# Weight parts loaded inside the value phase, and another pace for the row gathers, in a two-layer encoder with product-key experts

**Profiler page.** One profiled execution on the slowest core, in us unless ns is written; L12 is line 12 of the kernel. 1 busy time (PEld: TensorE's weight loads), 2 busy tenths in 40 slices (PEclk: granted clock), 3 DMA queues, 4 the chain that ended last, 5 costly groups with the idle time before them and its releaser, 6 DMA issues.

```text
span 1598.2 us, 32148 instructions
## 1 busy us (share of the span) xinstructions
PE 1574.4 (99%) x11496; PEld 1539.6 (96%) x11496; DVE 1059.7 (66%) x2523; ACT 548.5 (34%) x1442; POOL 671.3 (42%) x552
## 2 busy tenths in 40 slices
PE   7999999999999999999999999999999999999998
PEld 6888999999999999999978889999999999999998
DVE  4784789688888544443467847996888884444444
ACT  5686521655554000000067754126555530000000
POOL 6616604554555333323175175135445563333321
PEclk9999999999999999999999999999999999999999
DMA  9026289899999999999961252989999999999996
GB/s 358 8 106 264 93 300 339 316 410 409 409 409 410 409 410 406 409 405 408 404 233 66 97 234 68 355 313 365 409 410 409 409 409 409 409 410 409 403 409 248
DMA packets 141941, 525.75 MB, mean 329 GB/s; under 512 B 16160, under 2 KB 19744, under 8 KB 139424
## 3 DMA queue, kind: packets, MB, share of 16 engines
q1 hardware_dynamic: 86336, 322.57, 51.5%
q0 software_dynamic: 55520, 202.14, 32.3%
HBM read 523.60 MB, written 1.05 MB: 328 GB/s over the span
## 4 chain that ended last, share of the span: by engine, by line
PE 92%; DVE 3%; ACT 3%; issue 1%; POOL 1%; DMA 0%; SPq 0%; DVEq 0%; ACTq 0%; POOLq 0%
PE ps L604 91%; PE ps L601 2%; DMA x<-in_x 0%; POOL wl L572 0%; DVE grid L1423 0%; DVE negmax L1427 0%; ACT grid L297 0%; ACT grid L984 0%; ACT wh L1020 0%; ACT grid L1083 0%; ACT fhl L1006 0%; ACT grid L970 0%; DVE x L1485 0%; POOL wl L566 0%; ACT wh L1136 0%
## 5 line engine op out<-in xcount | busy, mean ns | idle before, releaser
L604 PE MATMUL ps<-grid,nat 128*128 128x160 f32 (+1 forms) x3712 | 520.5, 299 | 0.0
L604 PE MATMUL ps<-grid,ring 128*128 128x160 f32 (+1 forms) x3712 | 520.3, 299 | 0.0
L604 PEld LDWEIGHTS ps<-grid,nat 128*128 128x128 f32 x3712 | 508.6, 190 | 0.0
L604 PEld LDWEIGHTS ps<-grid,ring 128*128 128x128 f32 x3712 | 508.6, 190 | 0.0
L1714 DVE SCALAR_TENSOR_TENSOR grid<-grid,amount 128x1024 f32<-128x1024 f32 x96 | 123.4, 1285 | 153.3 <-DMA grid<-in_peer_v,lists 153.3
L1714 DVE SCALAR_TENSOR_TENSOR grid<-gath_a,amount,grid 128x1024 f32<-128x1024 f32 x94 | 120.7, 1284 | 145.0 <-DMA gath_a<-in_peer_v,lists 144.8
L586 POOL DMA_INDIRECT gath_a<-in_u_rows,lists x96 | 130.1, 1356 | 178.9 <-DVE dots L1683 124.1
L566 POOL TENSOR_TENSOR wl<-grid,wh 128x512 fp32r<-128x512 f32 (+2 forms) x128 | 142.1, 1142 | 145.1 <-ACT wh L1020 129.3
L586 POOL DMA_INDIRECT gath_a<-in_peer_v,lists x96 | 101.9, 1062 | 201.0 <-DVE grid L1714 69.6
L586 POOL DMA_INDIRECT grid<-in_peer_v,lists x96 | 101.4, 1056 | 194.1 <-DVE grid L1714 65.7
L1020 ACT ACTIVATE wh<-grid 128x512 fp32r<-128x512 f32 (+2 forms) x128 | 67.9, 575 | 312.7 <-DMA grid<-in_w_in 273.9
(11 more groups left out here) (203 smaller groups left out, 1749.9 us busy)
## 6 DMA issues: line engine op xcount, KB each, us to landing
nat<-in_peer_v SPq DMA_DIRECT2D x128, 512.0 KB, 11.0
ring<-in_peer_v SPq DMA_DIRECT2D x128, 512.0 KB, 11.2
nat<-in_peer_u SPq DMA_DIRECT2D x104, 512.0 KB, 7.5
ring<-in_peer_u SPq DMA_DIRECT2D x104, 512.0 KB, 7.4
grid<-in_peer_u SPq DMA_DIRECT2D x48, 512.0 KB, 6.5
grid<-in_peer_wq SPq DMA_DIRECT2D x8, 2048.0 KB, 10.4
grid<-in_w_out SPq DMA_DIRECT2D x2, 4096.0 KB, 12.7
grid<-in_w_in SPq DMA_DIRECT2D x3, 2048.0 KB, 16.6
```

Source lines behind the costliest of these rows:

```text
L604: return nc.tensor.matmul(dst, a, b, start=first, stop=last)
```

**Old kernel.**

- median of 3 runs: 1600.01 us
- the profiled execution's own time: 1600.01 us
- its span in the profile: 1598.2 us
- TensorE (PE) busy: 1574.4 us, 99%
- VectorE (DVE) busy: 1059.7 us, 66%
- ScalarE (ACT) busy: 548.5 us, 34%
- GpSimd (POOL) busy: 671.3 us, 42%
- moved by DMA: 525.75 MB, mean 329 GB/s
- chain that ended last: TensorE 92% of the span

**Reference program.**

```python
for l in range(DEPTH):                                   # 2 layers
    h = rms_norm(x, norm_mix[l]) @ w_in[l]               # 1024 x 2400, the "w_in" of this document
    ...                                                  # four mixers on the columns of h
    x = x + heads.reshape(B, S, D_MIX) @ w_out[l]
    x = x + peer_ffn(rms_norm(x, norm_ffn[l]), peer_wq[l], peer_keys[l], peer_u[l], peer_v[l])

def peer_ffn(h, w_q, sub_keys, u_tab, v_tab):            # u_tab, v_tab: 16384 x 1024
    ...                                                  # idx: 128 experts for each token, gate: softmax
    act = jax.nn.gelu(jnp.einsum('td,thkd->thk', hb, jnp.take(u_tab, idx, axis=0)))
    return jnp.einsum('thk,thkd->td', gate * act, jnp.take(v_tab, idx, axis=0))
```

**Patch.** Three things. The v gathers wait for finished v blocks (`y_done`) and no more for landed ones; the first 18 rather than 12 rows beyond row 0 have no such wait, and the last row waits for 118 finished blocks rather than for the landing of block 122. In layer 0 the loop that issues v blocks 8 to 127 is written out, and the eight parts of the first `w_in` chunk (176 KB each) are issued between v blocks, each when its place in `grid` is free. The other 40 parts are issued after all 128 blocks are done; before, each waited only for the blocks of its own place.

```diff
-FREE_ROWS, LAST_ROW_AT = 12, 122
+FREE_ROWS, LAST_ROW_AT = 18, 118
...
+CHUNKS_IN_V = 1
...
                         load_small(l + 1)
-                        loop(sp, 1, NO, fetch_oct_v)
-                        for c, k, end in WIN_PARTS:
-                            if 4096 + end - CHUNKS[c][1] < NK * DT:
-                                sp.wait_ge(y_done, past[y_done] + min(NK, -(-(4096 + end) // DT)))
-                            load_in_part(l + 1, c, k)
+                        parts_left = [w for w in WIN_PARTS if w[0] < CHUNKS_IN_V]
+                        for q in range(1, NO):
+                            for s in range(OCT):
+                                sp.wait_ge(y_done, past[y_done] + q * OCT + (s + 1 - OCT))
+                                fetch_v(q, s)
+                                freed = (q * OCT + s + 1 - OCT) * DT
+                                for w in parts_left:
+                                    if 4096 + w[2] <= freed or 4096 + w[2] - CHUNKS[w[0]][1] >= NK * DT:
+                                        load_in_part(l + 1, *w[0:2])
+                                        parts_left.remove(w)
+                                        break
+                        sp.wait_ge(y_done, past[y_done] + NK)
+                        for w in parts_left + [w for w in WIN_PARTS if w[0] >= CHUNKS_IN_V]:
+                            load_in_part(l + 1, *w[0:2])
...
                         if m > NR + FREE_ROWS:
-                            b = (m - NR - FREE_ROWS) * LAST_ROW_AT // (NR - 1 - FREE_ROWS)
-                            pool.wait_ge(nat_in[b % OCT], past[nat_in[b % OCT]] + 16 * (b // OCT + USES + 1))
+                            pool.wait_ge(y_done, past[y_done] + (m - NR - FREE_ROWS) * LAST_ROW_AT // (NR - 1 - FREE_ROWS))
```

**Predicted.** The prediction took TensorE to set the pace in the value phase, with the DMA engines also full at 409 GB/s. It summed 0 removed from the path and 0 added, perhaps half a us either way: 1600.0 us, range 1597.0 to 1605.0.

**After the run.** New time over old: 1.006, so slower.

The changed kernel takes 1608.78 us (median of 6 runs, 1608.1 to 1609.88) beside 1599.58 us for the kernel before: the ratio is 1.006, 95% interval 1.005 to 1.007, so 9.2 us slower. The profiled execution took 1609.3 us, its span is 1607.5 us.

A forecast was written before the change was run, and what follows sets the result against it.

The forecast's parts named there:

- the room of a v block: Value phase: a block lands 11.0 us after issue, its buffer returns after eight blocks, about 17.4 us; 6.4 us slack.
- The rival: Value phases: six free gathers eat 7.7 us against 6.4, 1.3 per layer, plus 3.5 us weights: 1606 us; slower 0.22.
- A steady block asks for slightly less than now: Value phase after the free gathers: a block asks for 0.867 MB, 399 GB/s at 2.17 us, slightly less than now.
- The weight parts: Layer 0's value phase: 1.44 MB of the first weight chunk, 3.5 us of DMA time, less than the 6.4 us slack.
- The boundary between the layers: After layer 0's value phase: a wait for weights goes, but the turn of y follows anyway, so nothing is gained.
- the first rounding's wait for weights: Layer boundary: ScalarE's first rounding, which waits for weights until 796.79 us, no longer waits; nothing is gained by it.
- The second chunk: Weights after the layer boundary: needs about 2.2 + 5.1 us, lands near 808 to 810 us, first read at 812.07.
- the up-projection's weights: After the layer boundary: behind 8.4 MB (20.5 us), they land near 826 us and are read at 831.70.

**Why the prediction was wrong.**

It forecast 1600.0 us and no change; the kernel became 9.2 us slower (1599.58 to 1608.78 us, +0.6%).

**The main cause.** Six more row gathers run without a pace at the start of each value phase. With nothing else edited they took the kernel from 1598.77 to 1606.02 us, 7.2 us. With the new pace of the later rows as well it was 8.5 us (1607.30 us), and the weight parts made up the rest. The six rows put up to 3.1 MB ahead of the v blocks on DMA engines that are already full at 409 GB/s; v blocks issued some 40 us into layer 0's phase land in 17.4 us instead of 12.8; that is more than TensorE can wait, and it takes a block each 2.56 us instead of 2.17 until the rows in the queue are worked off.

**The step that failed: the room of a v block.** The prediction put the slack at 17.4 - 11.0 = 6.4 us. Both terms were off. A block is issued when the block before it in its buffer is done, and only the seven blocks in the other buffers lie between that and its own turn: 7 x 2.17 = 15.2 us, not eight blocks and 17.4 us. And 11.0 us is a median over both layers; in the stretch where the free rows and the weight parts act, blocks took 12.8 us. The slack there was 2.4 us. The runs bear out about 15 us. With landings of up to 13.2 us (the kernel before) and 14.3 us (rows paced by finished blocks, nothing else changed) TensorE doesn't wait in layer 0's value phase; with landings of 15.1 to 15.9 us (three more free rows) it waits three times for up to 0.4 us, and with about 17 us (six more) ten times.

**The rival was right in kind.** The strongest way to a slower time was the six free gathers eating the slack in each layer, with the weights' transfer showing on top: 1606 us, below the measured 1608.78. A slower time got a chance of 0.22, with 7.7 us of gathers set against 6.4; set against 2.4 us it would likely have been the forecast. Its sizes were off even so. The six rows alone lengthened the landing by 4.2 us (12.8 to 17.0), not by their whole transfer of 7.7 us, and cost 3.9 and 2.5 us in the two layers, not 1.3 in each. That the kernel with the six rows alone measured 1606.02 us too is luck: the rival's 1606 had the weights in it.

**"A steady block asks for slightly less than now".** The forecast rested on this mean and put the six rows at nothing in its sum, though they were 7.7 us of transfer against its own slack of 6.4. The mean was about right and didn't matter: from 740 to 790 us the DMA engines move 399 GB/s, where they moved 409, and v blocks issued in the last 30 us of layer 0's phase land in 8.3 us instead of 10.8. TensorE does as many matmuls in those 50 us as before, 370 records against 371. Bandwidth spared late didn't repay the waits taken early.

**The weight parts.** 3.5 us of transfer were taken to vanish in the slack. By themselves, with rows that wait for landed blocks, they cost 1.6 us (1600.36 beside 1598.77). With rows that wait for finished blocks, and 12 of them free, loads and pace cost 4.1 us (1602.83 beside 1598.77), though that pace without the loads costs nothing (1598.81 beside 1599.00). In the changed kernel itself layer 0 lost 1.8 us more than with the same 18 free rows and the same pace but the old loads, by one profiled execution of each. In the profiled execution with 12 free rows, loads and pace layer 0, where the loads are, lost 2.9 us, against 1.1 us with the loads alone; the first of these executions was 0.5 us above its kernel's median and the other 0.8 us below, so part of this gap can be chance. Another 1.8 us was lost in layer 1, which has no such loads: 1.3 us of it is one wait of TensorE for VectorE, which waited for a gather that took 19.0 us, and why it took so long is open.

A row that waits for a landed block gives way when blocks land late; one that waits for a finished block is held back only when TensorE itself is late. That this is how loads and pace act on each other is inferred from the three times and from one wait near the same place, 0.72 us against 1.70 us; no run held the rows back by hand.

**What held.** The boundary between the layers was forecast to gain and lose nothing: the first rounding's wait for weights went, and the chain from the value phase's end to the next layer's took 294.1 us in both kernels. The second chunk was there when ScalarE came to it. So were the up-projection's weights, but with less to spare than the 5.7 us forecast: they landed at 835.7 us, 2.1 us before they were read at 837.84. That the pace by finished blocks is harmless held for itself alone.

**A reading that deceived.** TensorE showed 100% busy over the value phase before, and of the 9.3 us by which the span grew, 5.9 us show as more busy time of TensorE for the same 11,496 matmul records. The Trainium skill, in "Perfetto Trace Analysis", section "Tensor Engine Instruction (MATMUL, LD_WEIGHTS)", says that the profiler estimates where a matmul ends and doesn't observe it; this trace agrees: four blocks are drawn with 8.86 us where the next four follow after 8.69, and a late block is drawn with 2.44 us of a step of 2.56 us, where the work takes 2.17, so 0.27 of the 0.39 us that it waits look like work. The counts of matmuls in a window and the landing times of one stretch show the wait; the busy share hides most of it.

**What to carry to other kernels.**

Where a ring of B buffers is refilled as each is freed, a transfer has B - 1 steps of the consumer to land in; compare that with the landing time in the worst stretch, not with the median of the run. When the DMA engines are full, a second stream that is let loose can take the first one's place, as it did here although its mean rate had been lowered, so count what may be in the queue at the worst moment. Where something else has to share the engines too, pacing the background stream by the landing of the stream that matters was the cheaper way here (1.6 us against 4.1 us with the weight parts); that it gives way by itself is the likely reason, and it didn't help against rows that were let loose before the pace began (7.2 us).

**What the runs showed of the hardware.**

Two streams with work queued, v blocks from SyncE's queue and row gathers from GpSimd's, shared the DMA engines by equal bytes: one block and one row of 0.524 MB each per 2.56 us, 205 GB/s each of 410. Both had some seven transfers under way then (rows landed 18.9 us after their issue, 7.4 steps of 2.56 us), so equal halves would come out of a service in order of issue as well. The kernel before speaks against that: from 558 to 576 us its rows landed 7.4 us after their issue and its v blocks, issued beside them, 12.8 us. The Trainium skill, in "DMA: Bandwidth & Descriptors", section "Queues, rings and completion order", says that each DMA engine goes round the queues that have work, a packet at a time; the equal halves and these two landing times agree with it. So the burst of gathers took half of the bandwidth for as long as it lasted.
